# A third slot for the split weights in a linear-recurrence layer of a four-layer kernel

## What was changed

A third slot is added for the split weights of the recurrence's projections, and a unit's slot comes from a list of ten. The splits are moved against the tiles: a unit is split about one tile further ahead, units 6 and 7 of a pair of heads follow the same tile, and unit 2 is split at the start of the layer. Room for the slot comes from the arena: the keys are made in place over their logarithms, so ScalarE now makes them after VectorE's last reading of the logarithms; and the near mask is built once, in the first layer, from the fp32 constants, so that the scan masks are no longer kept as bf16.

```diff
-        cb = sb("cb", NCB, bf16)
+        cb = sb("cb", NCB_KEPT, bf16)
+        near_mask = sb("near_mask", NEAR * 32)
...
             def high(self, n):
-                return self.highs[n % SLOTS]
+                return self.highs[self.slots[n % len(self.slots)]]
...
-        c_stream = SplitStream(two_halves(place_raw), two_halves(place_high), two_halves(place_low),
-                               w_arrived[5:7], c_hi, c_split)
+        c_highs, c_lows = two_halves(place_high), two_halves(place_low)
+        c_stream = SplitStream(two_halves(place_raw), c_highs, c_lows, w_arrived[5:7], c_hi, c_split,
+                               (1, 0, 2, 1, 0, 2, 0, 1, 2, 0))
...
+                    def scan_masks(raw):
+                        for b in range(4):
+                            bs = slice(32 * b, 32 * b + 32)
+                            m = raw[bs, :].rearrange("p (d l c) -> p d l c", d=2, l=8)
+                            o = near_mask[bs, :].rearrange("p (l c) -> p l c", l=NEAR)
+                            nc.vector.tensor_tensor(o[:, 0:5, :], m[:, 0, 0:5, bs], m[:, 1, 0:5, bs], O.add)
+                            last = nc.vector.tensor_copy(o[:, 5:6, :], m[:, 0, 7:8, bs])
+                        return last
...
-                            nc.vector.tensor_copy(cb[:, :], raw_cb).then_inc(S.ready, 1)
+                            nc.vector.tensor_copy(cb[:, :], raw_cb[:, 0:NCB_KEPT])
+                            scan_masks(raw_cb[:, CB["scan"][0]:CB["scan"][1]]).then_inc(S.ready, 1)
...
-        arena3 = csb("arena3", 25800)
+        c_highs.append(csb("c_high", HALF, f32r)[:, :])
+        c_lows.append(csb("c_low", HALF, f32r)[:, :])
+        arena3 = csb("arena3", 24584)
...
-        buf_k = [c(L), c(L)]
+        buf_k = [v[:, 0:L] for v in buf_nk]
...
-        SPLIT_AFTER = [[2], [3], [4], [], [5, 6], [7], [8], [9], [10], [11]]
+        SPLIT_AFTER = [[3], [4], [5], [], [6, 7], [8], [9], [10], [], [11, 12]]
...
-                            m = n - SLOTS
-                            c_stream.split_high(act, n, (S.pe_tile, 10 * (m // 10) + UNIT_DONE[m % 10]))
+                            m = c_stream.before(n)
+                            c_stream.split_high(act, n, m if m is None
+                                                else (S.pe_tile, 10 * (m // 10) + UNIT_DONE[m % 10]))
...
                     def key_weights(t, dr):
                         u = 2 * t + dr
-                        if t:
-                            act.wait_ge(S.key_sums, t)
-                        act.wait_ge(S.log_k, u + 1)
-                        nc.scalar.activation(buf_k[dr], buf_nk[dr][:, 0:L], A.Exp, scale=-1.0).then_inc(S.keys, 1)
                         act.wait_ge(S.exponents, u + 1)
+                        nc.scalar.activation(buf_k[dr], buf_k[dr], A.Exp, scale=-1.0).then_inc(S.keys, 1)
                         nc.scalar.activation(hz[:, dr, :], hz[:, dr, :], A.Exp).then_inc(S.state_keys, 1)
...
+                    high([2])
                     for t in range(CH + 2):
```

More of the change, by code:

```diff
@@ L88 @@
 CB, NCB = columns([("ident", P), ("up", P), ("low", P), ("cmp", NB * 32), ("scan", 2 * 8 * P)])
+NCB_KEPT = CB["cmp"][1]
+NEAR = 6
 class Sems:
@@ L255, in program, with __init__ @@
         class SplitStream:
-            def __init__(self, raws, highs, lows, arrived, hi, split):
+            def __init__(self, raws, highs, lows, arrived, hi, split, slots=tuple(range(SLOTS))):
                 self.raws, self.highs, self.lows = raws, highs, lows
                 self.arrived, self.hi, self.split = arrived, hi, split
+                self.slots = slots
             def raw(self, n):
@@ L266, in high, with before @@
             def high(self, n):
-                return self.highs[n % SLOTS]
+                return self.highs[self.slots[n % len(self.slots)]]
             def low(self, n):
-                return self.lows[n % SLOTS]
+                return self.lows[self.slots[n % len(self.slots)]]
+            def before(self, n):
+                return next((m for m in range(n - 1, max(n - 1 - len(self.slots), -1), -1)
+                             if self.slots[m % len(self.slots)] == self.slots[n % len(self.slots)]), None)
             def fetch(self, sp, src, n):
@@ L1366, in program @@
         am = [c(P), c(P)]
-        NEAR = 6
-        near_mask, near_prod = c(NEAR * 32), c(NEAR * 32)
+        near_prod = c(NEAR * 32)
         near_sum, block_mask = c(32), c(P)
@@ L1420, in out_place @@
                     return shared_[:, :].rearrange("p (k t) -> p k t", k=KT)[:, :, L + i * P:L + (i + 1) * P]
-                return ring[:, (i - 2) * HALF:(i - 1) * HALF].rearrange("p (k n) -> p k n", k=KT)
+                return ring[:, (3 - i) * HALF:(4 - i) * HALF].rearrange("p (k n) -> p k n", k=KT)
             def out_raw(n):
@@ L1469, in tables @@
                             bs = slice(32 * b, 32 * b + 32)
[L1470 to L1474, removed]
+                            last = nc.vector.memset(block_mask[bs, bs], 1.0)
                         link(last)
@@ L1561, in weigh @@
                         dve.wait_ge(S.keys, 2 * h + 2)
-                        nc.vector.tensor_tensor(buf_ks, buf_k[0], buf_k[1], O.add).then_inc(S.key_sums, 1)
+                        nc.vector.tensor_tensor(buf_ks, buf_k[0], buf_k[1], O.add)
                         dve.wait_ge(S.exp_z, h + 1)
@@ L1574, in masks @@
                             dve.wait_ge(S.chunk_out, i - 1)
-                        nc.vector.tensor_tensor(near_prod, bank[:, P:P + NEAR * 32], near_mask, O.mult)\
+                        nc.vector.tensor_tensor(near_prod, bank[:, P:P + NEAR * 32], near_mask[:, :], O.mult)\
                             .then_inc(S.tree, 1)
@@ L1725, in high @@
                                 continue
-                            m = n - SLOTS
-                            c_stream.split_high(act, n, (S.pe_tile, 10 * (m // 10) + UNIT_DONE[m % 10]))
+                            m = c_stream.before(n)
+                            c_stream.split_high(act, n, m if m is None
+                                                else (S.pe_tile, 10 * (m // 10) + UNIT_DONE[m % 10]))
                     def units_after(i):
                         if i >= OUT - 3:
-                            return [[OUT - 1, OUT], [OUT + 1], []][i - OUT + 3]
+                            return [[OUT], [OUT + 1], []][i - OUT + 3]
                         return [10 * (i // 10) + u for u in SPLIT_AFTER[i % 10]]
@@ L1814, in out_high @@
                         if n < OUT + 4:
-                            act.wait_ge(S.pe_tile, OUT + (-3, -3, -1, 0)[n - OUT])
+                            act.wait_ge(S.pe_tile, OUT + (-3, -3, -2, 0)[n - OUT])
                         else:
```

## The program it belongs to

```python
def forget_terms(z, lb):
    log_f = jnp.logaddexp(jnp.log(lb), jnp.log1p(-lb) + jax.nn.log_sigmoid(z))
    k = (1 - lb) * jax.nn.sigmoid(-z)
    return k, log_f

def c_layer(x, xc, ...):
    q, zf, zb, i, g = split_cols(modulate(x, shift, scale) @ w_in, widths)      # 1024 -> 5 x 1024
    zfc, zbc, ic = split_cols(modulate(xc, shift_c, scale_c) @ w_in[...], widths)
    q = jax.nn.silu(to_heads(q, C_KEY_DIM)) * (C_KEY_DIM ** -0.5)
    o_f = hgrn2_direction(q, i, zf, ..., reverse=False)   # S_t = diag(f_t) S_{t-1} + k_t v_t^T,  o_t = S_t^T q_t
    o_b = hgrn2_direction(q, i, zb, ..., reverse=True)
    y = hgrn2_readout(o_f + o_b, g, g_norm, w_out)
    return layer_norm(DEEPNORM_ALPHA * x + gate * y, ln_g, ln_b)
```

## Baseline

| | |
|---|---|
| median of 3 runs | 2430.63 us (2423.94 to 2431.16) |
| profiled execution, its span | 2435.1 us |
| TensorE busy, matmuls | 2270.5 us (93%) |
| VectorE busy | 1474.0 us (61%) |
| ScalarE busy | 1089.0 us (45%) |
| GpSimd busy | 204.4 us (8%) |
| recurrence layer in the span | about 484 to 960 us |

### One profiled run, no edit

The page is one execution under the profiler, slowest core; times in us unless marked ns, Lnnn a source line. Parts: engine busy times, 40 slices in busy tenths (PEclk is TensorE's granted clock), DMA queues, the critical chain, the costliest instruction groups (busy, mean ns, idle before and its releaser), DMA issues. The chain is left out here.

```text
span 2435.1 us, 36144 instructions
## 1 busy us (share of the span) xinstructions
PE 2270.5 (93%) x15278; PEld 1873.8 (77%) x15278; DVE 1474.0 (61%) x2260; ACT 1089.0 (45%) x1735; POOL 204.4 (8%) x104
## 2 busy tenths in 40 slices
PE   6999889789999988798899999999998999999998
PEld 4888667578888867677588888886786588888886
DVE  2133583838787796547668666348456677666356
ACT  3221372547567673435634334244335634334243
POOL 0000101513223230101000000000101000000000
PEclk8999999899999999899999999999999999999999
DMA  9111106211111112231022222321230022222321
GB/s 370 53 60 62 35 2 225 96 52 55 51 53 53 53 62 93 87 121 36 1 99 97 94 104 87 113 105 68 103 124 18 4 85 87 104 90 100 113 104 52
DMA packets 35201, 205.19 MB, mean 84 GB/s; under 512 B 3936, under 2 KB 5472, under 8 KB 14816
## 3 DMA queue, kind: packets, MB, share of 16 engines
q1 hardware_dynamic: 35040, 202.88, 23.3%
HBM read 200.77 MB, written 2.10 MB: 83 GB/s over the span
## 5 line engine op out<-in xcount | busy, mean ns | idle before, releaser
L300 PE MATMUL ps<-a_high,w_high 128*128 128x512 f32 (+1 forms) x1680 | 626.0, 373 | 28.4 <-DVE a_low L2610 18.5
L301 PE MATMUL ps<-a_low,w_high 128*128 128x512 f32 (+1 forms) x1680 | 618.3, 368 | 0.0
L302 PE MATMUL ps<-a_high,w_low 128*128 128x512 f32 (+1 forms) x1680 | 618.1, 368 | 0.0
L2228 DVE TENSOR_TENSOR w_low<-raw_ring,w_high 128x2048 fp32r<-128x2048 f32 x102 | 234.0, 2295 | 268.6 <-ACT w_high L2222 264.1
L300 PEld LDWEIGHTS ps<-a_high,w_high 128*128 128x128 f32 x1680 | 317.8, 189 | 91.1 <-DVE w_low L2228 19.6
L301 PEld LDWEIGHTS ps<-a_low,w_high 128*128 128x128 f32 x1680 | 318.0, 189 | 53.1 <-issue 1.4
L302 PEld LDWEIGHTS ps<-a_high,w_low 128*128 128x128 f32 x1680 | 317.9, 189 | 52.5
L2222 ACT ACTIVATE w_high<-raw_ring 128x2048 fp32r<-128x2048 f32 x102 | 195.2, 1914 | 340.5 <-PE ps L302 252.8
L300 PE MATMUL ps<-x_high,place_high 128*128 128x512 f32 (+1 forms) x704 | 252.4, 359 | 13.7 <-POOL place_low L292 7.8
L301 PE MATMUL ps<-x_low,place_high 128*128 128x512 f32 (+1 forms) x704 | 246.5, 350 | 0.0
L302 PE MATMUL ps<-x_high,place_low 128*128 128x512 f32 (+1 forms) x704 | 246.4, 350 | 0.0
(11 more groups left out here) (395 smaller groups left out, 3972.3 us busy)
## 6 DMA issues: line engine op xcount, KB each, us to landing
raw_ring<-w_dram SPq DMA_DIRECT2D x110, 1024.0 KB, 4.9
arena<-w_dram SPq DMA_DIRECT2D x26, 1024.0 KB, 7.9
place_raw<-wc_dram SPq DMA_DIRECT2D x48, 512.0 KB, 3.6
place_raw<-w_dram SPq DMA_DIRECT2D x11, 1024.0 KB, 4.9
ab_raw<-w_dram SPq DMA_DIRECT2D x10, 1024.0 KB, 5.0
x<-xT_dram SPq DMA_DIRECT2D x4, 512.0 KB, 14.4
out_dram<-x SPq DMA_DIRECT2D x1, 2048.0 KB, 7.2
arena<-r_dram SPq DMA_DIRECT2D x2, 992.0 KB, 5.9
```

What stands on the lines that cost most here:

```text
L300: nc.tensor.matmul(out, wh, xh, start=start, stop=False)
L301: nc.tensor.matmul(out, wh, xl, start=False, stop=False)
L302: return nc.tensor.matmul(out, wl, xh, start=False, stop=stop)
L2228: nc.vector.tensor_tensor(self.low(n), self.raw(n), self.high(n).bitcast(f32), O.subtract)\
```

## Measured

Faster: a run takes 1.2% less time than it did.

The changed kernel takes 2400.81 us (median of 4 runs, 2400.08 to 2402.08) against 2430.89 us for the kernel before (2423.94 to 2435.59 beside it). The ratio is 0.9877, with a 95% interval of 0.9864 to 0.9891: 30.1 us faster, twice what was forecast, and outside the range.

The account below looks back on a forecast made before the run. TensorE was taken to bound the recurrence layer. Gains of 9.0 us (first pair) and 4.5 us (later pairs), 13.5 us, plus about 1 us for masks, gave 2416 us, range 2408 to 2426 us.

Parts of the forecast that it names:

- The waits for GpSimd: Recurrence layer: TensorE's eight waits for a weight unit's low part, 16.5 us, would go almost wholly as waits for GpSimd.
- the sum: Gain added up: 9.0 us of the first pair and 4.5 us of later pairs, 13.5 us, plus about 1 us for masks.
- The waits for VectorE: TensorE's waits in the scan for VectorE, 9.2 us, would stay; part of the later pairs' 7.5 us might reappear there.
- the later pairs' 7.5 us of waits for GpSimd: Small TensorE waits after the first pair of heads; 60% of them, 4.5 us, counted as gain.
- the first pair: First pair of heads, before the scans fill the other engines: waits of 6.0 and 3.0 us, all 9.0 us counted as gain.
- the 1 us for the masks no longer built at the layer's start: Start of the layer: about 1 us gained because masks are no longer built there.
- The last head's wait for ScalarE: TensorE's one wait for ScalarE at the end, 6.3 us, would stay.
- The feared way: 16 key exponentials, 0.57 us each, after VectorE's chain delay emptying PSUM, no split gain: 2440 us; slower by over 0.3%: 0.05.

## Looking back

### Why the prediction was wrong: it held waits for VectorE and the clock as fixed, and both moved

The main cause of the measured gain, 30.1 us, is the times at which the weight units are split. With the third slot, the keys in place and the mask all kept and only the old split times put back, the kernel took 2431.33 us against 2430.46 for the kernel before, a ratio of 1.0001. The slot alone brings nothing; it makes room for the new times, and whether these would do as much with two slots was not run. What the times do has three parts: no wait for GpSimd is left, VectorE's work no longer stands behind GpSimd's, and TensorE's clock falls less often.

- **The waits for GpSimd: right.** The prediction said that all eight waits of TensorE for a unit's low part, 16.5 us, would go. They are gone, none is left. Putting the old times back for the first pair of heads alone, where two waits of 6.0 and 3.0 us stood, cost 11.8 us (2412.64 us against 2400.81); the sum had counted 9.0.
- **The waits for VectorE: the step that failed.** The prediction kept the 9.2 us of waits for VectorE's large multiply (128 x 3584) and let them grow, by counting only 60% of the later pairs' 7.5 us of waits for GpSimd. They fell to 1.5 us. GpSimd's subtract, the split that makes a unit's low part, and VectorE's multiplies of two SBUF operands shut each other out: a large multiply that takes 3.88 us alone took up to 6.09 in the kernel before, and the smaller ones ahead of it 3.50 for a pair instead of 1.29, when GpSimd had started ahead of them or inside the pair. So it was in just the five of the eight heads in which TensorE waited for the multiply. In the changed kernel GpSimd starts 0.3 to 1.4 us behind the start of the multiply in six of the eight heads; all eight multiplies take 3.88 us, and the split behind one up to 5.79 us instead of 2.4, unseen. In the first head a split still comes ahead of the pair (2.73 us instead of 1.29), and there the 1.5 us are left. Two runs show that this order is the cause. In the kernel before, with one wait added that holds the split until VectorE has reached the multiply, those waits vanished, those for GpSimd were 17.5 us, and the time was 2423.03 us, 7.4 us less. In the changed kernel, with ScalarE's part of that split moved ahead of two copies, TensorE waited 12.2 us for the multiply, and the time was 2411.85 us, 11.0 us more.
- **Why the order turned round.** ScalarE starts GpSimd, and came to that split, in the first head of a pair, 1.88 us behind the start of TensorE's decay matmuls, which stand just ahead of this work, before, and 3.77 us after. In the first head of a pair TensorE no longer stood 1.63 us for GpSimd, so it and VectorE reach their work earlier against ScalarE's chain, which was not shortened. In the second head the new list puts two splits behind the tile ahead of it instead of one, so ScalarE comes one split later to the roots of the readout's norm and to all that follows them. This reading is from the traces; only its outcome was tried. The new order was not forecast: moving that one instruction of ScalarE by some 1.6 us costs a third of the gain (11.0 of 30.1 us).
- **The clock: left out.** The sum counted waits at their own length. In the kernel before, the granted clock fell to its lower level, 1.2 GHz, behind several of them: a mean of 0.59 in the 7 us that begin within the 6.0 us wait, and 0.72 around the end of one of 1.85 us. Over the layer up to its last projections the mean was 0.97 before, over 387 us, and 0.99 after, over 357 us: 0.03 x 387 - 0.01 x 357 = 8 us of full clock, give or take 4 for the rounding. The five low stretches behind waits give 0.42 x 8 + 0.24 x 7 + 3 x 0.28 x 6 = 10 us, with none after. Both figures are of the two profiled executions, whose spans stand 36.8 us apart. They are no further share of the 30.1 us: the 11.8 and the 7.4 us hold what the clock cost there.
- **The rest.** By difference, what is left for the six small waits for GpSimd in the later pairs, 7.5 us, is 30.1 - 11.8 - 7.4 = 10.9 us or, with 11.0 in place of 7.4, 7.3 us. They were not run alone. Against the 14.5 us that the prediction added up, 15.6 us more came: 7.4 from the order of GpSimd and VectorE, 2.8 from the first pair (11.8 against 9.0), and by difference 6.4 from the small waits (10.9 against 4.5), less the 1 us for the masks no longer built at the layer's start, which no run shows. The part of the small waits is argued, not measured. The last head's wait for ScalarE stayed, 6.3 us before and 6.8 after, as forecast.
- **The feared way.** Sixteen exponentials that follow VectorE's chain were to cost up to 9.1 us. With them in place and the old split times the kernel took as long as before (ratio 1.0001, 0.9989 to 1.0014), so the 9.1 us did not come; a cost of up to some 3 us would not show.

The Trainium skill has the rule for the failed step: in "SBUF — State Buffer", "Who interferes with whom", a VectorE instruction with two SBUF inputs contends with a GpSimd instruction that reads SBUF, and "issue order, not op shape, decides who blocks". The traces agree on both sides: 3.88 us became 6.09 when GpSimd was first, and 2.4 became 5.78 when VectorE was. The same section of the Trainium skill also says that VectorE instructions with at most one SBUF input, outside certain modes, stay out of it; that agrees too, as an operation with one operand from PSUM took its 0.74 us at 734.72 in the middle of GpSimd's 5.78.

### What to carry to other kernels

Before counting a wait as fixed, look for instructions of VectorE whose duration differs between repeats (3.88 and 6.09 us here) and see what GpSimd was doing: if they shut each other out, the order of their starts is part of the price: here one start moved by 1.6 us was worth 11.0 of 30.1 us. Put the work that nobody waits for behind the start of the critical instruction by a wait, as one added wait did here for 7.4 us in the kernel before, instead of leaving the order to chance. And price a stop of TensorE above its own length where rows show its clock lower behind it: 9.0 us of waits cost 11.8 us here, 0.8 of it a wait elsewhere.

### What the runs showed of the hardware that was not expected

- The durations are those of an engine that stops, not of two that share: VectorE's 0.68 us sum behind a split took 2.89 us, which is its own time and 2.2 of a split's 2.4; GpSimd's split that started 0.16 us behind the 3.88 us multiply took 5.97 us, where the rest of the multiply and a split's own time come to 3.88 - 0.16 + 2.4 = 6.1, and the multiply kept its 3.88.
- The lower clock also followed short waits, but not every one. In the kernel before it fell behind three of the five waits of 1.85 us (mean 0.72 from 656, 704 and 806 us on, over 6 us each) and not behind the two that end at 761.24 and 863.65 (1.00). The 3.0 us wait was followed by it there (0.76 from 537 to 544 us), and not when the same wait came back with the old times of the first pair (1.00 from 535 to 545).
- The times agree with an effect that varies: the kernel before, with thirteen waits for GpSimd and the multiply, ran between 2423.94 and 2438.31 us in 23 runs, the changed kernel, with one of 1.5 us, between 2400.08 and 2402.08 in four. That the clock alone makes this spread was not tried.
